# Moving the router's late operands out of the tenth weight slot, loading that slot earlier, and adding identity products in TensorE's pauses

## The chip, the cores and the metric

One Trainium2 chip, one core. The metric is the device time of one execution in microseconds (us). All times below are from one profiled execution of the kernel before, unless a median is named.

## What is computed

A hybrid decoder block on 512 tokens (16 meta tokens are put in front) of width 1024, all in float32. A gated linear attention and a causal convolution of 31 taps run side by side, are merged by gates and projected by `w_out`, and the result is added to the residual `h`. Then follows a mixture of experts with 64 experts in 8 groups of 8:

```python
g_prob = softmax(hn2 @ w_rg + b_rg);  g_w, g_idx = top_k(g_prob, 1)
e_logits = (hn2 @ w_re + b_re) of the chosen group
top_p, top_i = top_k(softmax(e_logits), 2)
weights = g_w * top_p / sum(top_p)
y = sum over the 2 experts of weights * ((silu(x @ w_gate[e]) * (x @ w_up[e])) @ w_down[e])
out = rmsnorm(h + y) * final_norm_g
```

Each expert has three matrices of 2 MB (gate, up, down), so the experts' weights are 192 transfers of 2 MB, and nearly every byte that the kernel reads is one of them.

## The kernel before

The kernel is written for the five engines by hand, one instruction stream each, tied by semaphores. A wait holds everything behind it on its engine. The tokens are four tiles of 128 rows (`NT = 4`).

**Weight slots.** Each engine sees one on-chip buffer, `arena`. The experts' weights go through ten slots of it (`WSLOTS`, 4096 words a partition each), in the order in which TensorE uses them. SyncE (SP) issues the loads (`expert_load(m)`, L450): loads 0 to 5 during the projections, loads 6 to 8 when the `w_out` matrix has been used, load 9 after two waits (L486 and L487), and load m from 10 on when TensorE has finished with the m-9th weight matrix:

```python
            sp.wait_ge(sem("onehot_ready"), 1)
            sp.wait_ge(sem("first_done"), 3)
            expert_load(9)
            for m in range(NSLOTS, 3 * NE):
                sp.wait_ge(sem("weights_used"), m - NSLOTS + 1)
                expert_load(m)
```

The tenth slot, `SC + 3 * D` up to `GTB`, is where the router keeps its small operands (logits, one-hots, `first_oh`, `Asum`, `big2` and others, handed out by `arr`). That is why load 9 waits for the routing.

**Routing.** VectorE (DVE) and TensorE (PE) work in two batches, tiles 0 and 1 (`b = 0`), tiles 2 and 3 (`b = 1`), while TensorE multiplies by `w_out` (`out_half`, L762), transposes `h` (`turn_h2`, L771) and computes logits (L786). `route(b)` on DVE picks the group and two experts: many small operations through the helpers `tt` (L1585) and `red` (L1588). It ends with `A[0]`, `A[1]` and `Asum = A[0] + A[1]` and signals `choice_ready` (L1627). `ranks(b)` on PE (L795 to L797) counts each token's place among those of its expert. `first_onehots(b)` on DVE turns these into the one-hot rows `first_oh` of experts 0 and 1 (L1638, then four of L1641), and `first_rows(b)` on PE (L804, 32 products) gathers the tokens of experts 0 and 1 with them. PE's counts for all experts (L831) come between `ranks(1)` and `first_rows(1)`.

**After the routing.** DVE works through the ranks, one-hots and weights, waits for `hn2_stored1`, and joins the gathered rows (`xT[0]`, L1715, in two halves of four). With the first half PE starts `gate(0)` (L855). Then `up(0)`, `slots_by_row` (L839), `gate(1)`, `up(1)` and so on follow; the rows of experts 2 and 3 come through an indirect transfer that needs the index table that DVE makes from `slots_by_row`.

**The normed rows.** ScalarE (ACT) writes the four tiles of `hn2` alternately to two places, `hn2[0]` at `SC` and `hn2[1]` at `SC + D`, which is `SB`. GpSimd (POOL) stores each to `hn_rows` in HBM (L1262). `hn2_stored1` reaches 32 when tiles 1 and 3, both from `hn2[1]`, have landed. POOL then waits for `hn2_stored0` and `hn2_stored1`, each at 32, and clears `xg` (L1281).

Of the kernel before, what the change touches and what calls it, by code (L numbers as in the profile page):

```python
# [34 lines left out]
P = 128  # L35
D = 1024
KT = D // P
T = 512
# [3 lines left out]
NT = T // P  # L42
# [4 lines left out]
NG, EPG = 8, 8  # L47
NE = NG * EPG
DE = 512
CAP = 64  # L50
# [11 lines left out]
def program(nc, x, meta, norm1_g, w_in, w_decay_up, b_decay, gla_norm_g, conv_w, conv_b, conv_ln_g,  # L62
            conv_ln_b, w_pw2, b_gate, w_out, norm2_g, w_rg, b_rg, w_re, b_re, w_eg, w_eu, w_ed,
            final_g, out):
    ALU = mybir.AluOpType
# [3 lines left out]
    with ctx:  # L69
        sems = {}  # L70

        def sem(name):
            if name not in sems:
                sems[name] = ctx.enter_context(nc.semaphore(name))
            return sems[name]
# [13 lines left out]
        PS = ctx.enter_context(nc.psum_tensor("PS", [P, 8, 512], FP))  # L89
# [12 lines left out]
        def view(at, n, pattern=None, parts=P, **kw):  # L102
            v = arena[0:parts, at:at + n]
            return v.rearrange(pattern, **kw) if pattern else v

        RING = take(3 * 4096)
        HNT = take(KT * L)
        UB = take(8 * 542)
        CV = take(8 * T)
# [7 lines left out]
        SB = take(D)  # L117
# [7 lines left out]
        PRM = take(320)  # L125
        IDN = take(P)
        ONE = take(P)
        MEAN = take(P)
# [32 lines left out]
        ident = view(IDN, P)  # L161
        ones = view(ONE, P)
        mean_w = view(MEAN, P)
        before = view(LTM, P)
        ss = view(SMALL, 8)
        rs = view(SMALL + 8, 8)
# [33 lines left out]
        xr = view(QF, NT * D, "p (i d) -> p i d", i=NT)  # L200
# [11 lines left out]
        def arr(n, pattern=None, **kw):  # L212
            at = rt[0]
            rt[0] += n
            assert rt[0] <= TH
            return view(at, n, pattern, **kw)
# [2 lines left out]

        oh = arr(32, "p (i g) -> p i g", i=NT)  # L220
        tb = arr(32, "p (i g) -> p i g", i=NT)
        eg = arr(32, "p (i g) -> p i g", i=NT)
        prod = arr(256, "p (i g e) -> p i g e", i=NT, g=NG)
        sel = arr(32, "p (i g) -> p i g", i=NT)
        sel2 = arr(32, "p (i g) -> p i g", i=NT)
        o12 = [arr(32, "p (i g) -> p i g", i=NT) for _ in range(2)]
        m4 = [arr(4) for _ in range(8)]
        first_oh = arr(NT * P, "p (i c) -> p i c", i=NT)
        first_rank = arr(8, "p (i e) -> p i e", i=NT)
        iota_low = arr(CAP)  # L230
        early = arr(NE)
        kept = [SC + 2 * D]

        def keep(n, pattern=None, **kw):
            at = kept[0]
            kept[0] += n
            assert kept[0] <= Z9
            return view(at, n, pattern, **kw)
# [6 lines left out]
        blk = keep(8)  # L245
        A2 = keep(512, "p (k c) -> p k c", k=2)
        A = [A2[:, k, :] for k in range(2)]
        Asum = arr(256)
        Ccnt = keep(NE)
        nx = keep(64)  # L250
        end = keep(64)
        start = keep(64)
        big2 = arr(512)
        OR = view(MID + D, 512)
        AB = view(MID + D + 512, 8 * (NE + 2))
        OR_over, AB_over = view(MID + 1536, 512), view(MID + 768, 128)
        ends = view(MID + D, 16 * NE, "p (b e) -> p b e", b=16)
        prod_over = view(PRM + 8, 256, "p (i e) -> p i e", i=NT)
        slots_of = view(PRM + 8, 256)
        desc8 = arr(8)  # L260
        be_f = keep(16)
        ones64 = keep(64)
        assert rt[0] <= TH
# [99 lines left out]
        n = 0  # L363
# [47 lines left out]
        def _(sp):  # L411
# [71 lines left out]
            expert_load(7)  # L483
            expert_load(8)

            sp.wait_ge(sem("onehot_ready"), 1)  # L486
            sp.wait_ge(sem("first_done"), 3)  # L487
            expert_load(9)

            for m in range(NSLOTS, 3 * NE):  # L490
# [5 lines left out]
            with sp.If(flag > 0):  # L496
                sp.wait_ge(sem("weights_used"), 3 * NE)
                with sp.Fori(0, NX) as i:
                    sp.wait_ge(sem("over_free"), i + 1)
                    e = sp.value_load(over_e[0:1, bass.ds(i, 1)], min_val=0, max_val=NE - 1)  # L500
# [23 lines left out]
        def _(pe):  # L524
# [46 lines left out]
            b = next_pair()  # L571
            pe.wait_ge(sem("first_values_loaded"), 16)
            for hf in range(2):
                pe.wait_ge(sem("xT_taken"), 4 + hf)
                pe.wait_ge(sem("xT_taken_act"), 3 + hf)
                for k in range(KT):
                    t = pe.matmul(PS[:, b + hf, 0:HALF], ring[0][:, k, 0:P], hnT[:, k, HALF * hf:HALF * hf + HALF],  # L577
                                  start=(k == 0), stop=(k == KT - 1))
            t.then_inc(sem("pair_done"), 1)
            pe.wait_ge(sem("prow_loaded"), 16 * 9)  # L580
            for a, (r0, n) in enumerate(((0, P), (P, 120), (PB, R_END))):
                t = pe.transpose(PS[:, 7, r0:r0 + n], prow[0:n, a, :], ident[0:n, 0:n])
# [66 lines left out]
            for j in range(2):  # L649
                w = chunk_ready(C_V + j)  # L650
                for i in range(NT):
                    b = next_single()
                    for k in range(KT):
                        t = pe.matmul(PS[:, b, :], hnT[:, k, P * i:P * i + P], w[:, k, :], start=(k == 0), stop=(k == KT - 1))  # L654
# [7 lines left out]
                b = next_single()  # L662
                for k in range(KT):
                    g = 32 * (k % 4)
                    t = pe.matmul(PS[g:g + 32, b, :], hnT[:, k, T - 16:T + META], w[:, k, :], start=(k < 4), stop=(k >= 4))
# [3 lines left out]
            for i in range(NT):  # L669
                t = pe.matmul(PS[:, 7, i:i + 1], sq_sum[:, P * i:P * i + P], mean_w[:, 0:1], start=True, stop=True)  # L670
# [60 lines left out]
            for b in range(NSLOT):  # L731
                n = C_GATES + b // 4
# [56 lines left out]
            def ranks(b):  # L789

                pe.wait_ge(sem("choice_ready"), b + 1)
                c = 2 * NE * b
                if b:
                    for i in range(2):
                        pe.matmul(PS[:, 7, c + NE * i:c + NE * i + NE], ones, early, start=(i == 0), stop=False)  # L795
                pe.matmul(PS[:, 7, c:c + 2 * NE], before, Asum[:, c:c + 2 * NE], start=(b == 0), stop=False)
                pe.matmul(PS[:, 7, c + NE:c + 2 * NE], ones, Asum[:, c:c + NE], start=False, stop=True).then_inc(sem("ranks_done"), 1)  # L797

            def first_rows(b):

                pe.wait_ge(sem("first_oh_ready"), b + 1)
                for k in range(KT):
                    for i in range(2 * b, 2 * b + 2):
                        t = pe.matmul(PS[:, 4 * b + k // 4, P * (k % 4):P * (k % 4) + P], xr[:, i, P * k:P * k + P], first_oh[:, i, :],  # L804
                                      start=(i == 2 * b), stop=(i == 2 * b + 1))
                    if k == KT - 1 or (b and k % 4 == 3):
                        t.then_inc(sem("first_done"), 1)
# [17 lines left out]
            logits(3)  # L825
            pe.wait_ge(sem("sgl_dve"), 24)
            first_rows(0)
            ranks(1)
            pe.wait_ge(sem("logits_taken"), NT)
            for m, v in enumerate((early, Asum[:, 2 * NE:3 * NE], Asum[:, 3 * NE:4 * NE])):  # L830
                t = pe.matmul(PS[:, 6, 128:128 + NE], ones, v, start=(m == 0), stop=(m == 2))  # L831
            t.then_inc(sem("counts_done"), 1)
            first_rows(1)

            def slots_by_row(bank, r, e, n):
# [112 lines left out]
            for i in range(NT):  # L948
                for e in range(2):
                    for g in range(2):  # L950
                        pe.matmul(PS[:, 2 * i + g, :], spread[e][CAP * g:CAP * g + CAP, P * i:P * i + P], ysb[e][CAP * g:CAP * g + CAP, :],  # L951
                                  start=(e == 0), stop=False)
# [371 lines left out]
        def _(dve):  # L1324
# [83 lines left out]
            n = 0  # L1408
# [21 lines left out]
            for h in range(H):  # L1430
                for c in range(NT + 1):
                    a, n = P * c, P if c < NT else META
# [151 lines left out]
            def tt(o, a, b, op):  # L1584
                link(dve.tensor_tensor(o, a, b, op))  # L1585
# [21 lines left out]
            def route(b):  # L1607

                two = slice(2 * b, 2 * b + 2)
                lgg = lg[:, two, 0:8]  # L1610
                lge = lg[:, two, 8:72].rearrange("p i (g e) -> p i g e", g=NG)
                oh4 = oh[:, two].rearrange("p i (g o) -> p i g o", o=1).to_broadcast([P, 2, NG, EPG])
                dve.wait_ge(sem("logits_taken"), 2 * b + 2)
                first_max(oh[:, two], lgg, m4[0], b)
                tt(prod[:, two], lge, oh4, ALU.mult)
                red(sel[:, two], prod[:, two].rearrange("p i g e -> p i e g"))
                first_max(o12[0][:, two], sel[:, two], m4[1], b)
                link(dve.scalar_tensor_tensor(out=sel2[:, two], in0=o12[0][:, two], scalar=-3e38, in1=sel[:, two], op0=ALU.mult, op1=ALU.add))
                first_max(o12[1][:, two], sel2[:, two], m4[2], b)
                cols = slice(2 * NE * b, 2 * NE * b + 2 * NE)  # L1620
                for k in range(2):
                    tt(A[k][:, cols].rearrange("p (i g e) -> p i g e", i=2, g=NG), oh4,
                       o12[k][:, two].rearrange("p i (o e) -> p i o e", o=1).broadcast_to([P, 2, NG, EPG]), ALU.mult)
                tt(Asum[:, cols], A[0][:, cols], A[1][:, cols], ALU.add)
                if b == 0:
                    tt(early, Asum[:, 0:NE], Asum[:, NE:2 * NE], ALU.add)
                dve.nop().then_inc(sem("choice_ready"), 1)  # L1627
                dve.tensor_tensor(eg[:, two], lgg, b3(m4[0][:, two], 8), ALU.subtract)
                link(dve.tensor_tensor(m4[3][:, two], m4[2][:, two], m4[1][:, two], ALU.subtract))
                dve.nop().then_inc(sem("weights_diff"), 1)  # L1630

            def first_onehots(b):

                dve.wait_ge(sem("ranks_done"), b + 1)
                two = slice(2 * b, 2 * b + 2)
                a4 = Asum.rearrange("p (i e) -> p i e", i=NT)[:, two, 0:2]
                r4 = PS[:, 7, 2 * NE * b:2 * NE * b + 2 * NE].rearrange("p (i e) -> p i e", i=2)[:, :, 0:2]
                link(dve.scalar_tensor_tensor(out=first_rank[:, two], in0=a4, scalar=-1000.0, in1=r4, op0=ALU.mult, op1=ALU.add))  # L1638
                for i in range(2 * b, 2 * b + 2):
                    for e in range(2):  # L1640
                        m = dve.tensor_scalar(first_oh[:, i, CAP * e:CAP * e + CAP], iota_low, first_rank[:, i, e:e + 1], rs[:, i:i + 1],  # L1641
                                              ALU.is_equal, ALU.mult)
                link(m)
                dve.nop().then_inc(sem("first_oh_ready"), 1)
# [249 lines left out]
```

## Time and profile before

| what | value |
|---|---|
| median of 3 executions | 1601.1 us (1599.56 to 1601.3) |
| profiled execution, its own time | 1600.63 us |
| its span, first to last instruction | 1598.8 us |
| mean granted TensorE clock | 0.994 of full |
| busy: PE / DVE / ACT / POOL | 1403.5 / 491.7 / 187.8 / 239.5 us |
| moved by DMA | 467.97 MB, mean 293 GB/s |

The span has two parts: the mixers up to about 603 us, in which TensorE is busy nearly all the time, and the experts, in which the weights stream in. The routing lies around the border of the two.

### The profile page before, as it was taken

The numbers are of one execution on the slowest core, as the hardware profiler recorded it, in microseconds if no ns is written. First come the engines' busy times: TensorE is split into PE (matmuls) and PEld (weight loads), VectorE is DVE, ScalarE is ACT, GpSimd is POOL, SyncE is SP. The second block draws the span as 40 slices with busy tenths as digits, with TensorE's granted clock in tenths as the row PEclk, the third lists the DMA queues.
The fourth block names the chain that finished last, engine by engine and source line by source line (L and its number), as shares of the span: only waits on it lengthen the run. The fifth ranks groups of instructions, "written<-read, shape, count | busy, mean of one in ns | idle before, by whom it ended". The sixth has DMA issues, their size and how long they took to land.

```text
span 1598.8 us, 18306 instructions
## 1 busy us (share of the span) xinstructions
PE 1403.5 (88%) x7838; PEld 810.2 (51%) x7838; DVE 491.7 (31%) x918; ACT 187.8 (12%) x368; POOL 239.5 (15%) x236
## 2 busy tenths in 40 slices
PE   8999999999999999999878778877877777777786
PEld 7888544555554456555444344444444444444442
DVE  2799977445322135311111110111111111111114
ACT  3004214222210011000000000000000000000001
POOL 1003803533220000111101101110110111111000
PEclk9999999999999999999999999999999999999999
DMA  7224221111118408999999999999999999999974
GB/s 221 73 86 159 74 84 53 53 53 53 53 53 293 188 31 361 408 424 424 424 426 423 425 424 426 426 424 426 424 424 425 425 424 426 425 426 425 425 307 183
DMA packets 72449, 467.97 MB, mean 293 GB/s; under 512 B 15004, under 2 KB 23512, under 8 KB 48303
## 3 DMA queue, kind: packets, MB, share of 16 engines
q1 hardware_dynamic: 62351, 456.38, 69.4%
q0 software_dynamic: 10000, 10.40, 1.9%
q8 instruction: 63, 1.03, 0.3%
q14 instruction: 19, 0.16, 0.0%
q10 hardware_dynamic: 16, 0.00, 0.0%
HBM read 466.33 MB, written 24.64 MB: 307 GB/s over the span
## 4 chain that ended last, share of the span: by engine, by line
PE 50%; DMA 47%; DVE 2%; issue 1%; ACT 0%; POOLq 0%; POOL 0%; SPq 0%; DVEq 0%; ACTq 0%
DMA arena<-w_ed 20%; PE PS L637 16%; DMA arena<-w_eg 15%; DMA arena<-w_eu 12%; PE PS L561 8%; PE PS L855 7%; PE PS L762 3%; PE PS L654 3%; PE PS L870 3%; PE PS L698 2%; PE PS L536 1%; PE PS L951 0%; PE PS L955 0%; PE PS L720 0%; PE PS L577 0%
## 5 line engine op out<-in xcount | busy, mean ns | idle before, releaser
L855 PE MATMUL PS<-arena 128*64 128x256 f32 x4096 | 496.5, 393 | 101.9 <-DMA arena<-w_eg 80.3
L855 PEld LDWEIGHTS PS<-arena 128*64 128x64 f32 x4096 | 302.9, 135 | 296.9 <-issue 130.9
L870 PE MATMUL PS<-arena 128*64 128x512 f32 x1024 | 233.3, 596 | 63.7 <-DMA arena<-w_ed 63.7
L637 PE MATMUL PS<-arena 128*128 128x512 f32 x576 | 251.4, 593 | 0.7 <-ACT arena L1002 0.7
L1800 DVE COPY arena<-PS 128x256 f32<-128x256 f32 x64 | 27.2, 425 | 536.9 <-PE PS L864 536.7
L870 PEld LDWEIGHTS PS<-arena 128*64 128x64 f32 x1024 | 79.6, 136 | 189.6 <-issue 186.7
L637 PEld LDWEIGHTS PS<-arena 128*128 128x128 f32 x576 | 108.0, 190 | 128.4 <-issue 127.1
L1417 DVE SCALAR_TENSOR_TENSOR arena<-arena 128x512 f32<-128x512 f32 x240 | 167.1, 773 | 0.0
L1277 POOL DMA_INDIRECT y_rows<-arena,to_rows x62 | 62.1, 1002 | 681.5 <-ACT arena L1141 672.7
L561 PE MATMUL PS<-arena 128*128 128x264 f32 x608 | 136.3, 386 | 0.0
L561 PEld LDWEIGHTS PS<-arena 128*128 128x128 f32 x608 | 115.4, 190 | 20.1 <-issue 0.4
L1737 DVE SCALAR_TENSOR_TENSOR arena<-arena,PS 128x256 f32<-128x256 f32 x64 | 26.9, 421 | 241.8 <-ACT arena L1148 241.8
L1148 ACT ACTIVATE arena<-PS 128x256 f32<-128x256 f32 x64 | 24.6, 384 | 621.1 <-PE PS L855 621.1
L1141 ACT ACTIVATE arena<-PS 128x512 f32<-128x512 f32 x64 | 38.2, 597 | 273.5 <-PE PS L870 267.1
L762 PE MATMUL PS<-arena 128*128 128x512 f32 x128 | 56.2, 594 | 1.7 <-DVEq L1552 1.7
L1269 POOL DMA_INDIRECT arena<-hn_rows,idx_pair x31 | 32.7, 1053 | 156.8 <-PE PS L846 140.2
L1209 POOL TENSOR_TENSOR arena<-arena 128x528 f32<-128x528 f32 x4 | 35.9, 9015 | 134.6 <-ACT arena L1011 134.6
L654 PE MATMUL PS<-arena 128*128 128x512 f32 x128 | 55.8, 594 | 0.0
L1494 DVE COPY_PREDICATED arena<-masks,PS 128x512 f32<-128x512 uint8 x32 | 23.5, 735 | 76.2 <-PE PS L698 62.4
L1804 DVE TENSOR_TENSOR arena<-PS,arena 128x1024 f32<-128x1024 f32 x31 | 38.0, 1225 | 14.2 <-PE PS L846 14.1
L654 PEld LDWEIGHTS PS<-arena 128*128 128x128 f32 x128 | 24.2, 190 | 31.3 <-issue 30.5
L762 PEld LDWEIGHTS PS<-arena 128*128 128x128 f32 x128 | 23.9, 190 | 30.2 <-issue 27.7
(227 smaller groups left out, 834.1 us busy)
## 6 DMA issues: line engine op xcount, KB each, us to landing
arena<-w_eg SPq DMA_DIRECT2D x64, 2048.0 KB, 47.5
arena<-w_eu SPq DMA_DIRECT2D x64, 2048.0 KB, 46.8
arena<-w_ed SPq DMA_DIRECT2D x64, 2048.0 KB, 47.1
arena<-w_in SPq DMA_DIRECT2D x10, 2048.0 KB, 7.8
arena<-w_in SPq DMA_DIRECT2D x8, 1024.0 KB, 9.5
y_rows<-arena SPq DMA_DIRECT2D x8, 512.0 KB, 12.0
arena<-w_pw SPq DMA_DIRECT2D x2, 2048.0 KB, 7.8
arena<-w_out SPq DMA_DIRECT2D x2, 2048.0 KB, 16.4
```

What stands on the lines that cost most here:

```text
L561: t = pe.matmul(PS[0:rows, b + hf, 0:HALF], w[:, k, cols], hnT[:, k, HALF * hf:HALF * hf + HALF], start=(k == 0), stop=(k == KT - 1))
L637: t = pe.matmul(PS[:, b, :], w[:, k, P * c:P * c + P], moving[:, k, 0:T], start=(k == 0), stop=(k == KT - 1))
L654: t = pe.matmul(PS[:, b, :], hnT[:, k, P * i:P * i + P], w[:, k, :], start=(k == 0), stop=(k == KT - 1))
L762: t = pe.matmul(PS[:, b, :], GT[:, k, P * i:P * i + P], w[:, k, :], start=(k == 0), stop=(k == KT - 1))
L855: t = pe.matmul(PS[CAP * g:CAP * g + CAP, bank, 256 * a:256 * a + 256], xv[:, k, col0:col0 + CAP], w[:, k, g], start=(k == 0), stop=(k == ...
L870: t = pe.matmul(PS[CAP * g:CAP * g + CAP, 6 + e, :], hT[e][:, j % 2, j // 2, :], w[:, j, 512 * g:512 * g + 512], start=(j == 0), stop=(j = ...
L1141: act.activation(ysb[e], PS[:, 6 + e, :], ACT.Copy).then_inc(sem(f"y_taken{e}"), 1)
L1209: pool.tensor_tensor(Bf[:, h, :], Bf[:, h, :], glu_t[h], ALU.add).then_inc(sem("decay_taken"), 1)
L1269: pool.indirect_dma_start(xg, None, hn2_d, bass.IndirectOffsetOnAxis(ap=idx_pair[:, i:i + 1], axis=0), bounds_check=T - 1, oob_is_err=Fals ...
L1277: pool.indirect_dma_start(y_d, bass.IndirectOffsetOnAxis(ap=to_rows[:, n:n + 1], axis=0), ysb[e], None, bounds_check=4 * T - 1, oob_is_err ...
L1417: m = dve.scalar_tensor_tensor(out=cv[:, d, :], in0=U[:, d, t:t + T], scalar=cw(t, d), in1=cv[:, d, :], op0=ALU.mult, op1=ALU.add)
L1804: dve.tensor_tensor(xT[i % 2], PS[:, 0:2, :].rearrange("p a (k t) -> p (a k) t", k=4), norm2_pk.rearrange("p (k o) -> p k o", o=1).to_broa ...
```

## The change

- `first_oh` becomes two buffers: batch 0 in a spare piece behind the fifth slot (`SPARE`), batch 1 at `SB + 768`, the last quarter of `hn2[1]`. `Asum`, `big2`, `eg`, `m4`, `early`, `iota_low`, `first_rank` and `desc8` get places outside the tenth slot.
- Since `first_oh[1]` lies in `hn2[1]`, `first_onehots(1)` waits on DVE for `hn2_stored1 >= 32` ahead of its four one-hots.
- Load 9 waits for `weights_diff >= 2`, which DVE signals at the end of `route(1)`, in place of `onehot_ready` and `first_done >= 3`.
- `route(b)` forms `Asum` from the sum of the two small one-hots, signals `choice_ready`, and makes `A[0]` and `A[1]` behind that.
- `keep_warm(n)`, n products of the identity with itself into an unused PSUM bank: seven behind `first_rows(0)`, two behind the counts.

```diff
-        first_oh = arr(NT * P, "p (i c) -> p i c", i=NT)
-        first_rank = arr(8, "p (i e) -> p i e", i=NT)
-        iota_low = arr(CAP)
-        early = arr(NE)
+        m4 = [view(PRM + 168 + 4 * i, 4) for i in range(8)]
+        SPARE = HNT + 12288
+        assert SPARE + 336 <= CV + 8 * T
+        first_oh = [view(SPARE, 2 * P, "p (i c) -> p i c", i=2), view(SB + 768, 2 * P, "p (i c) -> p i c", i=2)]
+        iota_low = view(SPARE + 256, CAP)
...
-        Asum = arr(256)
+        Asum = [view(PRM + 8, 2 * NE), view(MEAN, 2 * NE)]
+        early = keep(NE)
...
-        big2 = arr(512)
+        big2 = view(SB, 512)
...
-            sp.wait_ge(sem("onehot_ready"), 1)
-            sp.wait_ge(sem("first_done"), 3)
+            sp.wait_ge(sem("weights_diff"), 2)
             expert_load(9)
...
+            def keep_warm(n):
+                for _ in range(n):
+                    pe.matmul(PS[:, 2, 0:P], ident, ident, start=True, stop=True)
...
             first_rows(0)
+            keep_warm(7)
             ranks(1)
             pe.wait_ge(sem("logits_taken"), NT)
-            for m, v in enumerate((early, Asum[:, 2 * NE:3 * NE], Asum[:, 3 * NE:4 * NE])):
+            for m, v in enumerate((early, Asum[1][:, 0:NE], Asum[1][:, NE:2 * NE])):
                 t = pe.matmul(PS[:, 6, 128:128 + NE], ones, v, start=(m == 0), stop=(m == 2))
             t.then_inc(sem("counts_done"), 1)
+            keep_warm(2)
             first_rows(1)
...
+                tt(sel2[:, two], o12[0][:, two], o12[1][:, two], ALU.add)
+                tt(Asum[b].rearrange("p (i g e) -> p i g e", i=2, g=NG), oh4, expert(sel2), ALU.mult)
+                if b == 0:
+                    tt(early, Asum[0][:, 0:NE], Asum[0][:, NE:2 * NE], ALU.add)
+                dve.nop().then_inc(sem("choice_ready"), 1)
                 for k in range(2):
-                    tt(A[k][:, cols].rearrange("p (i g e) -> p i g e", i=2, g=NG), oh4,
-                       o12[k][:, two].rearrange("p i (o e) -> p i o e", o=1).broadcast_to([P, 2, NG, EPG]), ALU.mult)
-                tt(Asum[:, cols], A[0][:, cols], A[1][:, cols], ALU.add)
-                if b == 0:
-                    tt(early, Asum[:, 0:NE], Asum[:, NE:2 * NE], ALU.add)
-                dve.nop().then_inc(sem("choice_ready"), 1)
+                    tt(A[k][:, cols].rearrange("p (i g e) -> p i g e", i=2, g=NG), oh4, expert(o12[k]), ALU.mult)
...
                 link(dve.scalar_tensor_tensor(out=first_rank[:, two], in0=a4, scalar=-1000.0, in1=r4, op0=ALU.mult, op1=ALU.add))
+                if b:
+                    dve.wait_ge(sem("hn2_stored1"), 32)
                 for i in range(2 * b, 2 * b + 2):
```

## Rows read from the trace of the kernel before

**Rows 1.** The page, the span in 40 slices of 40 us: DMA and what it moved.
```profile
DMA  7224221111118408999999999999999999999974
GB/s 221 73 86 159 74 84 53 53 53 53 53 53 293 188 31 361 408 424 424 424 426 423 425 424 426 426 424 426 424 424 425 425 424 426 425 426 425 425 307 183
```

**Rows 2.** Waits of PE from 700 to 1570 us: total us, times, longest.
```profile
PE PS L855 <- DMA arena<-w_eg: 80.3, 51, 2.4
```

**Rows 3.** Timeline of SP's issues: start us, us, engine, line.
```profile
602.86 0.43 SPq L450 DMA_DIRECT2D arena<-w_eg  x1
621.05 0.33 SPq L450 DMA_DIRECT2D arena<-w_eu  x1
624.79 0.33 SPq L450 DMA_DIRECT2D arena<-w_ed  x1
...
651.49 0.33 SPq L450 DMA_DIRECT2D arena<-w_eu  x1
657.33 0.33 SPq L450 DMA_DIRECT2D arena<-w_ed  x1
660.76 0.33 SPq L450 DMA_DIRECT2D arena<-w_eg  x1
```

**Rows 4.** Windows: busy us of each engine, then TensorE clock, DMA share, GB/s.
```profile
603.00:620.00 17.00, 14.33 (x111) 14.00 (x111) 12.32 (x47) 4.59 (x13) 2.07 (x3) 0.90 0.97 398
620.00:622.00 2.00, 2.00 (x19) 1.54 (x20) 1.43 (x6) 0.00 (x0) 0.00 (x0) 1.00 0.05 16
...
652.00:654.00 2.00, 2.00 (x30) 1.68 (x31) 0.76 (x5) 0.00 (x0) 0.00 (x0) 1.00 1.01 308
...
658.00:660.00 2.00, 2.00 (x12) 0.68 (x10) 0.67 (x2) 0.00 (x0) 0.00 (x0) 1.00 0.88 254
...
700.00:1560.00 860.00, 698.73 (x4932) 387.37 (x4932) 108.67 (x206) 55.95 (x114) 86.05 (x85) 1.00 0.99 419
```

**Rows 5.** Timeline 600 to 622 us: start, us, engine, line, operation, [idle before].
```profile
607.28 3.78 PE L804 MATMUL PS<-arena 128*128 128x128 f32 x32
...
608.32 0.57 POOL L1262 DMA_DIRECT2D hn_rows<-arena  x1 [1.54 <-ACT arena L1125]
...
611.73 1.15 DVE L1585 TENSOR_TENSOR arena<-arena 128x16 f32<-128x16 f32 x4
...
613.42 0.69 DVE L1585 TENSOR_TENSOR arena<-arena 128x512 f32<-128x512 f32 x1
...
613.94 0.83 PE L831 MATMUL PS<-arena 128*128 128x64 f32 x6
614.22 0.16 DVE L1638 SCALAR_TENSOR_TENSOR arena<-arena,PS 128x4 f32<-128x4 f32 x1
614.41 0.98 DVE L1641 TENSOR_SCALAR arena<-arena 128x64 f32<-128x64 f32 x4
...
615.51 5.47 PE L804 MATMUL PS<-arena 128*128 128x128 f32 x32 [0.74 <-DVEq L1644]
...
618.89 0.95 POOL L1281 MEMSET arena<- 128x1024 f32 x1 [10.00 <-DMA hn_rows<-arena]
...
619.32 1.13 DVE L1715 SCALAR_TENSOR_TENSOR arena<-PS,arena 128x128 f32<-128x128 f32 x4
620.90 1.10 PEld L855 LDWEIGHTS PS<-arena 128*64 128x64 f32 x12
```

**Rows 6.** The tile hn_rows, 560 to 620 us: its four stores, issue to landing.
```profile
DMA to landing us min/median/max: 3.0/3.1/10.5
```

**Rows 7.** DMA queues from 608.3 to 612 us: packets, MB, share of engines.
```profile
q1 hardware_dynamic: 113, 1.59, 102.7%
```

**Rows 8.** The same, 612 to 618 us.
```profile
q1 hardware_dynamic: 136, 1.97, 77.1%
q0 software_dynamic: 135, 0.52, 21.5%
```

**Rows 9.** Windows around the second batch: columns as in rows 4.
```profile
616.00:620.00 4.00, 4.00 (x24) 4.00 (x24) 3.54 (x13) 0.00 (x0) 0.95 (x1) 0.60 0.93 397
```

More of the change, by code:

```diff
@@ L221, in program @@
         tb = arr(32, "p (i g) -> p i g", i=NT)
-        eg = arr(32, "p (i g) -> p i g", i=NT)
+        eg = view(PRM + 136, 32, "p (i g) -> p i g", i=NT)
         prod = arr(256, "p (i g e) -> p i g e", i=NT, g=NG)
@@ L226, in program @@
         o12 = [arr(32, "p (i g) -> p i g", i=NT) for _ in range(2)]
-        m4 = [arr(4) for _ in range(8)]
-        first_oh = arr(NT * P, "p (i c) -> p i c", i=NT)
-        first_rank = arr(8, "p (i e) -> p i e", i=NT)
-        iota_low = arr(CAP)
-        early = arr(NE)
+        m4 = [view(PRM + 168 + 4 * i, 4) for i in range(8)]
[3 more added lines that the diff above has]
+        iota_low = view(SPARE + 256, CAP)
+        first_rank = view(SPARE + 320, 8, "p (i e) -> p i e", i=NT)
+        desc8 = view(SPARE + 328, 8)
         kept = [SC + 2 * D]
@@ L259, in program @@
         slots_of = view(PRM + 8, 256)
-        desc8 = arr(8)
         be_f = keep(16)
@@ L795, in ranks @@
                         pe.matmul(PS[:, 7, c + NE * i:c + NE * i + NE], ones, early, start=(i == 0), stop=False)
-                pe.matmul(PS[:, 7, c:c + 2 * NE], before, Asum[:, c:c + 2 * NE], start=(b == 0), stop=False)
-                pe.matmul(PS[:, 7, c + NE:c + 2 * NE], ones, Asum[:, c:c + NE], start=False, stop=True).then_inc(sem("ranks_done"), 1)
+                pe.matmul(PS[:, 7, c:c + 2 * NE], before, Asum[b], start=(b == 0), stop=False)
+                pe.matmul(PS[:, 7, c + NE:c + 2 * NE], ones, Asum[b][:, 0:NE], start=False, stop=True).then_inc(sem("ranks_done"), 1)
+            def keep_warm(n):
+                for _ in range(n):
+                    pe.matmul(PS[:, 2, 0:P], ident, ident, start=True, stop=True)
             def first_rows(b):
@@ L803, in first_rows @@
                     for i in range(2 * b, 2 * b + 2):
-                        t = pe.matmul(PS[:, 4 * b + k // 4, P * (k % 4):P * (k % 4) + P], xr[:, i, P * k:P * k + P], first_oh[:, i, :],
+                        t = pe.matmul(PS[:, 4 * b + k // 4, P * (k % 4):P * (k % 4) + P], xr[:, i, P * k:P * k + P], first_oh[b][:, i - 2 * b, :],
                                       start=(i == 2 * b), stop=(i == 2 * b + 1))
@@ L1620, in route, with expert @@
                 cols = slice(2 * NE * b, 2 * NE * b + 2 * NE)
-                for k in range(2):
-                    tt(A[k][:, cols].rearrange("p (i g e) -> p i g e", i=2, g=NG), oh4,
-                       o12[k][:, two].rearrange("p i (o e) -> p i o e", o=1).broadcast_to([P, 2, NG, EPG]), ALU.mult)
-                tt(Asum[:, cols], A[0][:, cols], A[1][:, cols], ALU.add)
-                if b == 0:
-                    tt(early, Asum[:, 0:NE], Asum[:, NE:2 * NE], ALU.add)
-                dve.nop().then_inc(sem("choice_ready"), 1)
+                def expert(v):
+                    return v[:, two].rearrange("p i (o e) -> p i o e", o=1).to_broadcast([P, 2, NG, EPG])
+                tt(sel2[:, two], o12[0][:, two], o12[1][:, two], ALU.add)
[3 more added lines that the diff above has]
+                dve.nop().then_inc(sem("choice_ready"), 1)
+                for k in range(2):
+                    tt(A[k][:, cols].rearrange("p (i g e) -> p i g e", i=2, g=NG), oh4, expert(o12[k]), ALU.mult)
                 dve.tensor_tensor(eg[:, two], lgg, b3(m4[0][:, two], 8), ALU.subtract)
@@ L1635, in first_onehots @@
                 two = slice(2 * b, 2 * b + 2)
-                a4 = Asum.rearrange("p (i e) -> p i e", i=NT)[:, two, 0:2]
+                a4 = Asum[b].rearrange("p (i e) -> p i e", i=2)[:, :, 0:2]
                 r4 = PS[:, 7, 2 * NE * b:2 * NE * b + 2 * NE].rearrange("p (i e) -> p i e", i=2)[:, :, 0:2]
                 link(dve.scalar_tensor_tensor(out=first_rank[:, two], in0=a4, scalar=-1000.0, in1=r4, op0=ALU.mult, op1=ALU.add))
+                if b:
+                    dve.wait_ge(sem("hn2_stored1"), 32)
                 for i in range(2 * b, 2 * b + 2):
                     for e in range(2):
-                        m = dve.tensor_scalar(first_oh[:, i, CAP * e:CAP * e + CAP], iota_low, first_rank[:, i, e:e + 1], rs[:, i:i + 1],
+                        m = dve.tensor_scalar(first_oh[b][:, i - 2 * b, CAP * e:CAP * e + CAP], iota_low, first_rank[:, i, e:e + 1], rs[:, i:i + 1],
                                               ALU.is_equal, ALU.mult)
```

## The prediction, on record before the changed kernel ran

> **What bounds the kernel now.** I read the page's 40 slices first. From the fifteenth slice on the DMA engines move some 424 GB/s slice after slice [rows 1]; from 700 to 1560 us the mean is 419 GB/s at a share of 0.99 [rows 4]. The waits of PE in that time say the same from the other side: PE waits 51 times for a gate matrix, 80.3 us in all [rows 2]. So the expert part is a stream of 2.1 MB transfers, about 4.93 us each (2.097 MB at 425 GB/s, an estimate), and its end is its beginning plus its bytes, plus each hole in it. Work on PE after 700 us is worth nothing. What counts is when the stream begins and which holes it has.
>
> For the holes I took windows. It runs at 398 GB/s from 603 to 620, nearly stands still from 620 to 622 (share 0.05), is thin from 652 to 654 (308 GB/s) and from 658 to 660 (254 GB/s) [rows 4]. Against 425 GB/s the last two are worth 0.55 us (850 - 616 KB) and 0.8 us (850 - 508 KB). SP's issues name the cause: load 9 goes out at 621.05, when loads 6 to 8, issued by 602.86, have run dry; load 10 at 624.79 with the end of `gate(0)`; load 15 at 651.49; load 16 at 657.33; load 17 at 660.76 [rows 3]. From load 16 on PE is the faster one: from 700 to 1560 us it is busy 698.73 of 860 us [rows 4], 12.0 of the 14.8 us that an expert's three transfers take, so the queue fills and stays full. The last hole stands right ahead of load 16. **The end of the kernel is therefore the issue of load 16 plus a fixed amount**, and load 16 hangs on PE's chain: `first_rows(1)`, `gate(0)`, `up(0)`, `slots_by_row`, the index table, the transfer of the next rows, `gate(2)`. An earlier load 9 alone moves no issue of that chain.
>
> **The change, part by part.**
>
> *Load 9.* It goes out when `route(1)` ends, about 613.5 in place of 621.05 [rows 3]. Loads 6 to 8 end near 620.1, load 9 follows without a hole and is through at about 625.0. The hole at 620 closes, 2.2 us with the 1.2 us that an issue needs until its first bytes. Load 10 still waits for `gate(0)`, so this gain is kept only if `gate(0)` ends before about 623.8; else a hole opens behind load 9.
>
> *The new wait.* This is the dear part. DVE now waits for `hn2_stored1` at 32 ahead of the four L1641 of the second batch. POOL waits for that count too, and the trace shows when it came: the store of tile 3 is issued at 608.32, and the memset that waits for it begins at 618.89 after 10.00 us of idle time put to `hn_rows` [rows 5]. The four stores take 3.0 us at least and 10.5 at most to land [rows 6]; this one is the slow one, since it runs beside loads 6 to 8. Its bytes are all in the window from 612 to 618 (q0, 0.52 MB beside 1.97 MB of q1 [rows 8]); from 608.3 to 612 q1 has the engines alone [rows 7]. An earlier load 9 stands behind loads 6 to 8 in q1 and changes neither. In the old kernel the wait stood ahead of L1715 at 619.32, where it cost nothing.
>
> The sum: DVE starts L1641 at 618.9 in place of 614.41 [rows 5], +4.5. Four take 0.98, the hand-over to PE 0.12 (615.39 to 615.51), so `first_rows(1)` starts at 620.0. It has 32 products: 3.78 us for those of batch 0 at the full clock, 5.47 for those of batch 1 [rows 5], when the granted clock from 616 to 620 was 0.60, a mix of full and half [rows 9]. PE now stands idle from about 614.7 to 620.0, longer than the pauses that came before that low stretch, so I do not take the full rate. Bounds: 3.78 and twice that, 7.56. I take 5.47, the nearest row: it ends at 625.5. DVE meanwhile has its 3.93 us from the end of L1641 (615.39) to L1715 (619.32) and then 1.13 for the first half of `xT[0]`: 619.9 + 3.93 + 1.13 = 625.0. `gate(0)` starts at the later, 625.5, against 620.98 (615.51 + 5.47): **+4.5 us**. With the full clock DVE would set it, +4.0; with the half clock throughout, 627.6, +6.6. The store's count may have come as early as 618.0, the end of its bytes: 0.9 less, 3.1 at the lowest.
>
> POOL's memset (0.95 us [rows 5]) is released by the same count as the four L1641. I cost this meeting at nothing; if DVE stood behind it, 0.95 more, so 7.5 is the upper bound. The Trainium skill ("SBUF — State Buffer", "Who interferes with whom") says that a DVE `tensor_scalar` in a two-port mode and a GpSimd operation exclude one another for a whole instruction; by that rule the sum would be 4.5 + 0.95 = 5.4 us, and no row here shows these two meeting.
>
> *What waits behind it.* On DVE, `big2`, rank, one-hots, weights and L1715, all counted above. On PE, `first_rows(1)` and with it loads 10 and on: load 10 goes out at 629.3. On the stream that makes a hole from 625.0 to 630.5; against load 9's old end (622.2 + 4.93 = 627.1) the stream is 3.4 us late there already, whatever follows. Loads 15 and 16 go out 4.5 us later, at 656.0 and 661.8, as nothing between `gate(0)` and them waits for a weight (loads 2 to 8 are in by 620), and the thin places come back at the same distance. So the whole 4.5 us reaches the end.
>
> *The choice.* The four L1585 that end it take 1.15 us [rows 5], some 0.29 each; three wide ones give way to a narrow and a wide one: `choice_ready` 0.3 to 0.4 us earlier. The two products `A[k]`, about 0.6 us, go behind it, ahead of the 0.69 us product at 613.42 and of L1638 [rows 5]. Net, DVE reaches L1638 about 0.2 us later. Both hide under the 4.5 us wait; without it they would cost 0.2 us.
>
> *Identity products.* A 128x128 product takes 0.118 us (3.78 / 32 [rows 5]): seven are 0.83 us, two are 0.24. The seven lie between 611.06, the end of `first_rows(0)`, and 613, when PE has no choice yet; the two behind the counts, which end at 614.77 [rows 5]. With 5 us of pause still behind them I give them no effect on the clock; their gain at most is the 1.7 us between 5.47 and 3.78, of which DVE's 625.0 lets 0.5 through. Batch 0 has the same rearrangement in time that PE spends on `w_out`, and its `first_oh` has no new wait: nothing.
>
> **The time.** The profiled execution took 1600.6; plus 4.5 is 1605.1. The median of the runs shown is 0.5 higher, so 1605.6, 0.28% above before; I say 1605.5. About 0.2%, 3.2 us, is what a measurement of this kernel can tell from no change.
>
> **Rivals.**
>
> *The wait is free* (same). The count comes before DVE asks. Then `gate(0)` would be set by DVE: L1715 now ends at 620.45, with the 0.2 us from `A[k]` 620.65, against 620.98. So even with a full clock only 0.3 us come out: about 1600.3 (1600.8 by the median). Against it stand the 10.5 us of landing. Chance 0.06.
>
> *The store goes earlier* (same). In 612 to 618 its packets alternate one to one with q1's (135 and 136 [rows 8]). Had they done so from 609 on, the same 6 us would end at 615 and the count come near 615.5 to 616; the shift would be 1.1 to 1.6 us, the time 1601.7 to 1602.7. Against it: 113 packets of q1 and none of q0 until 612 [rows 7]. Chance 0.08. The Trainium skill ("DMA: Bandwidth & Descriptors", "Queues, rings and completion order") says that each engine goes round the queues that have work, a packet at a time; this case is what that rule gives if the store's work is there at once.
>
> *The delay is taken up* (same). Something between `gate(0)` and load 16 has slack that I do not see and the hole at load 10 is shorter than 3.2 us: 1601 to 1603.5. Chance 0.04.
>
> *The stream closes up* (faster). `gate(0)` ends by 623.8, load 10 follows load 9 without a hole, and PE's chain is early enough for loads 15 and 16. That gives 2.2 + 0.55 + 0.8 = 3.5 us: 1597. It decides only if PE is a full microsecond earlier than now, where DVE allows 0.3. Chance 0.05.
>
> *My forecast*: 0.77, with its own range 3.1 to 7.5 us, 1603.7 to 1608.6. Nearly all of it is slower by over 0.2% (0.76; 0.01 to same). Same: 0.06 + 0.08 + 0.04 + 0.01 = 0.19. Faster: 0.05. The range from 1602.0 to 1608.5 holds the forecast and the upper part of the two middle rivals.
>
> **What would show it.** DVE idle some 4.4 us ahead of the second batch's L1641, released by the store; L1641 at about 618.9; `first_rows(1)` from 620.0, 3.8 to 7.6 us; load 9 issued near 613.5, load 10 near 629.3, loads 15 and 16 near 656 and 662; no hole at 620 but one of 5 us from 625; the last weight 4.5 us later. The forecast is wrong if the store lands before 616, or if load 16 goes out within 3 us of 657.33.

## The result, and the profile after

| | before | changed |
|---|---|---|
| median | 1601.1 us (7 runs, 1599.56 to 1602.89) | 1606.63 us (7 runs, 1605.4 to 1607.27) |
| ratio | | 1.0032, 95% interval 1.0023 to 1.0042 |
| profiled execution, span | 1600.63, 1598.8 | 1607.27, 1605.5 |
| granted TensorE clock | 0.994 | 0.989 |

The changed kernel is slower by 0.32% (5.5 us between the medians), where 0.28% was forecast. The mechanism is the forecast one. Its terms were not all of the right size. All executions here and below ran in the chip's fast state; a ratio is an estimate of its own, with its interval, and can differ a little from the quotient of two medians.

SP's issues, to be held beside [rows 3]. The line numbers have moved: `expert_load` is L452, `gate` and `up` L862, `first_rows` L809, the identity products L802, the one-hots L1653, `xT[0]` L1727, POOL's store L1269 and its memset L1288.

```profile
603.80 0.43 SPq L452 DMA_DIRECT2D arena<-w_eg  x1
614.51 0.33 SPq L452 DMA_DIRECT2D arena<-w_eu  x1
632.48 0.33 SPq L452 DMA_DIRECT2D arena<-w_ed  x1
...
657.57 0.33 SPq L452 DMA_DIRECT2D arena<-w_eu  x1
663.39 0.33 SPq L452 DMA_DIRECT2D arena<-w_ed  x1
```

The lines are loads 8, 9, 10, 15 and 16. Load 8 is issued 0.94 us later than in [rows 3], before anything of the routing's second batch has run. Over the profiled executions of this study, where it was not held back, it lies between 602.39 and 605.12, so distances below are counted from it. From load 8 to load 9 the changed kernel needs 10.7 us in place of 18.2: the load is early, as meant. From load 8 to load 16 it needs 59.6 in place of 54.5.

The same windows as in [rows 4], moved to where the holes now are:

```profile
603.00:620.00 17.00, 12.01 (x104) 11.70 (x104) 8.17 (x32) 4.79 (x13) 1.12 (x2) 0.93 0.96 384
620.00:625.00 5.00, 3.03 (x14) 3.03 (x15) 4.05 (x11) 0.00 (x0) 0.94 (x1) 0.50 1.01 433
625.00:631.00 6.00, 6.00 (x42) 5.02 (x43) 2.81 (x11) 0.00 (x0) 0.00 (x0) 0.75 0.10 41
631.00:633.00 2.00, 2.00 (x22) 1.22 (x20) 0.00 (x0) 0.00 (x0) 0.00 (x0) 1.00 0.00 0
```

The hole at 620 is gone, and one of nearly 8 us begins at about 625.7: load 9 has ended, and load 10 waits for `gate(0)`. The granted clock from 620 to 625 is 0.50, the lower of its two levels.

The timeline around the wait, beside [rows 5]:

```profile
609.25 0.57 POOL L1269 DMA_DIRECT2D hn_rows<-arena  x1 [1.54 <-ACT arena L1132]
...
611.84 1.73 PE L802 MATMUL PS<-arena 128*128 128x128 f32 x14
...
615.30 0.16 DVE L1648 SCALAR_TENSOR_TENSOR arena<-arena,PS 128x4 f32<-128x4 f32 x1
620.57 1.29 DVE L1653 TENSOR_SCALAR arena<-arena 128x64 f32<-128x64 f32 x4 [5.12 <-DMA hn_rows<-arena]
620.59 0.94 POOL L1288 MEMSET arena<- 128x1024 f32 x1 [10.76 <-DMA hn_rows<-arena]
621.97 6.70 PE L809 MATMUL PS<-arena 128*128 128x128 f32 x32 [6.20 <-DVEq L1656]
...
625.90 1.13 DVE L1727 SCALAR_TENSOR_TENSOR arena<-PS,arena 128x128 f32<-128x128 f32 x4 [0.15 <-PE PS L809]
628.60 1.57 PE L862 MATMUL PS<-arena 128*64 128x256 f32 x12
```

DVE is ready at 615.5 and stands still for 5.12 us; the brackets name the store. POOL starts 0.02 us after DVE, on the same count. PE stands still for 6.20 us and then needs 6.70 us for what took 5.47 [rows 5]. The store's landing and the queue that carries it, beside [rows 6] and [rows 8]:

```profile
DMA to landing us min/median/max: 2.9/3.1/11.2
```

```profile
q0 software_dynamic: 133, 0.52, 21.2%
```

The second line is the window from 612.94 to 618.94. The store is issued 0.93 us later here (609.25 against 608.32), so this is the stretch that [rows 8] show for the old kernel, and it moved the same 0.52 MB. The bytes were not slower as a whole. What came late is the very end: q0 has a single packet after 619.9, 10.65 us behind the issue, and the old kernel none after 618.5, 10.2 us behind its own.

### The profile page after: what moved, and what is told of

The parts are those of the page before. It is cut to its first block, busy times and chain, and to the rows that moved or that the text cites. A ratio compares the mean times of both kernels' runs of the same rounds, so it can differ in the third digit from the quotient of the medians.

```text
span 1605.5 us, 18344 instructions
## 1 busy us (share of the span) xinstructions
PE 1410.5 (88%) x7856; PEld 815.1 (51%) x7856; DVE 492.4 (31%) x920; ACT 187.8 (12%) x368; POOL 239.2 (15%) x236
## 4 chain that ended last, share of the span: by engine, by line
PE 50%; DMA 48%; DVE 1%; issue 0%; ACT 0%; POOL 0%; POOLq 0%; SPq 0%; DVEq 0%; ACTq 0%
DMA arena<-w_ed 20%; PE PS L638 15%; DMA arena<-w_eg 15%; DMA arena<-w_eu 12%; PE PS L562 8%; PE PS L862 7%; PE PS L763 3%; PE PS L655 3%; PE PS L877 3%; PE PS L699 2%; DMA hn_rows<-arena 1%; PE PS L537 1%; PE PS L958 0%; PE PS L962 0%; PE PS L721 0%
## 5 line engine op out<-in xcount | busy, mean ns | idle before, releaser
L862 PE MATMUL PS<-arena 128*64 128x256 f32 x4096 | 496.3, 393 | 96.9 <-DMA arena<-w_eg 75.0
L862 PEld LDWEIGHTS PS<-arena 128*64 128x64 f32 x4096 | 302.8, 135 | 291.6 <-issue 126.6
```

The costliest lines, as they stand in the source:

```text
L862: t = pe.matmul(PS[CAP * g:CAP * g + CAP, bank, 256 * a:256 * a + 256], xv[:, k, col0:col0 + CAP], w[:, k, g], start=(k == 0), stop=(k == ...
```

## The experiments

All twelve kernels that were run after the result are listed here. "gate(0)" and "load 16" are distances in us from the issue of load 8 in the profiled execution (where load 8 was held back, from load 6's plus 0.85, their usual distance). Each ratio is to the kernel before, run on the same chip.

| kernel | ratio (95% interval) | gate(0) | load 16 |
|---|---|---|---|
| before | 1 | 18.0 | 54.5 |
| changed | 1.0032 (1.0023 to 1.0042) | 24.8 | 59.6 |
| e1, wait taken out | 0.9995 (0.9986 to 1.0004) | 18.0 | 54.4 |
| e2, before plus the wait | 1.0031 (1.0019 to 1.0042) | 22.7 | 59.2 |
| e3, changed, no products | 1.0027 (1.0017 to 1.0038) | 24.1 | 60.5 |
| e4, changed, loads 7 and 8 held | 1.0006 (0.9997 to 1.0015) | 17.9 | 54.3 |
| e5, e1, no products | 0.9995 (0.9986 to 1.0004) | 18.2 | 54.6 |
| e6, e1, load 9 late | 0.9999 (0.999 to 1.0008) | 18.0 | 54.4 |
| e7, changed, 48 products | 1.0049 (1.0035 to 1.0063) | 25.8 | 62.0 |
| e8, changed, memset later | one execution, 1605.55 us | 23.7 | 60.1 |
| e9, changed, 26 products | 1.0033 (1.0021 to 1.0044) | 23.2 | 59.5 |
| e10, e1, store and xT first | 0.9988 (0.9979 to 0.9997) | 16.0 | 52.1 |
| e11, e10, places ahead | 0.9993 (0.9984 to 1.0002) | 16.0 | 54.0 |
| e12, e10, load 8 not held | 0.9988 (0.9979 to 0.9997) | 17.6 | 54.0 |

**e1: the change without its wait.**

```diff
-        first_oh = [view(SPARE, 2 * P, "p (i c) -> p i c", i=2), view(SB + 768, 2 * P, "p (i c) -> p i c", i=2)]
+        first_oh = [view(SPARE, 2 * P, "p (i c) -> p i c", i=2)] * 2
...
-        big2 = view(SB, 512)
+        big2 = view(SC, 512)
...
-                    dve.wait_ge(sem("hn2_stored1"), 32)
+                    dve.wait_ge(sem("first_done"), 1)
```

DVE also waits for `hn2_stored0` ahead of `big2`, and POOL's memset waits until `big2` has been read.

> The changed kernel, with the second batch's one-hots in the first batch's buffer (free once first_rows(0) is done, some 3 us earlier) and big2 in hn2[0], so that nothing ahead of the one-hots waits for tile 3's store; POOL clears xg when big2 has been read. If the wait for the store is the cause, gate(0) starts at about 620.5 to 621 as in the kernel before, L1641's counterpart starts within 0.3 us of the end of the counts, and the time is 1599.5 to 1601.5. If something else in the change costs the 5.5 us (the reordering, the identity products, load 9 running beside the store), the time stays at 1605 or more.

Median 1601.2 us. PE's rows:

```profile
615.93 3.84 PE L809 MATMUL PS<-arena 128*128 128x128 f32 x32 [0.82 <-DVEq L1657]
...
621.12 7.47 PE L862 MATMUL PS<-arena 128*64 128x256 f32 x64 [1.36 <-DVE arena L1730]
```

The whole loss is gone, and nothing is won. `first_rows(1)` runs at the full rate, 1.6 us faster than in the kernel before, and yet `gate(0)` starts at the old distance: now DVE (`xT[0]`, L1730) is what PE waits for. That is the bound which the rival "the wait is free" named.

**e2: the wait alone, put into the kernel before.**

```diff
+                if b:
+                    dve.wait_ge(sem("hn2_stored1"), 32)
                 for i in range(2 * b, 2 * b + 2):
```

> The kernel before with the one added wait, hn2_stored1 >= 32 ahead of the second batch's one-hots, and nothing else of the change. If the wait is the whole cause: 1605.5 to 1607.5, as the changed kernel, though load 9 goes out only after first_rows(1), near 627, and the stream stands still from 620 to 628. If the early load 9 is worth its 2.2 us also beside the wait, this one is slower than the changed kernel by about that: 1608 to 1609. If the wait is not the cause: 1601.

Median 1606.12 us. Loads 9 and 16, and the wait:

```profile
626.50 0.33 SPq L450 DMA_DIRECT2D arena<-w_eu  x1
...
662.91 0.33 SPq L450 DMA_DIRECT2D arena<-w_ed  x1
```

```profile
619.66 1.29 DVE L1643 TENSOR_SCALAR arena<-arena 128x64 f32<-128x64 f32 x4 [3.79 <-DMA hn_rows<-arena]
```

One added line costs what the whole change costs. Load 9 goes out 12 us later than in the changed kernel, and the ratios agree within their intervals, so the early load returned nothing that can be measured beside the wait. In this profile `gate(0)` is 4.7 us late and load 16 is 4.7 us late: the delay goes through undiminished.

**e3: no identity products.** Both `keep_warm` calls are taken out of the changed kernel.

> The changed kernel without its nine identity products. By my sum they have no effect, since about 5 us of idle time follow them: 1606 to 1607.5, first_rows(1) between 5.5 and 7.6 us. If they hold the clock up, first_rows(1) takes 7.5 us and the time rises by 0.5 to 1 us. If they cost something in PE's order, the time falls.

Median 1606.1 us, `first_rows(1)` 6.36 us against 6.70. They neither held the clock through this pause nor cost anything that the ratios show.

**e4: the store beside one load.**

```diff
             expert_load(6)
+            sp.wait_ge(sem("weights_diff"), 2)
             expert_load(7)
             expert_load(8)
-
-            sp.wait_ge(sem("weights_diff"), 2)
             expert_load(9)
```

> The changed kernel with loads 7 and 8 held back with load 9 until route(1) has ended (about 613.5), so that tile 3's store shares the queues with load 6 alone. If the store is slow because it runs beside three loads, it lands some 3 to 4 us after its issue, by 613, the wait in first_onehots(1) costs nothing, and gate(0) starts near 621. The stream then has a hole from 608 to 615, and loads 7 to 15 follow without one; load 16 would start near 659.5 behind them, so the time is 1600.5 to 1602.5 although the stream began 7 us later. If the store is slow by itself, the wait stays and the time is 1607 or more.

Median 1603.28 us, ratio 1.0006. The landing times of the four stores, and the stream in the hole that was made:

```profile
DMA to landing us min/median/max: 2.9/3.1/3.4
```

```profile
609.00:612.00 3.00, 3.00 (x29) 3.00 (x28) 2.52 (x15) 1.10 (x5) 0.39 (x1) 1.00 0.45 175
612.00:615.00 3.00, 2.64 (x22) 2.31 (x21) 2.57 (x10) 1.39 (x7) 0.56 (x1) 1.00 0.41 76
```

The same wait in the same place costs nothing when the store lands in 3.4 us. What made the wait dear is that the store ran beside loads 7 and 8. Two loads held back by 11 us leave the time at most 0.15% above before. They are not quite free: I expected 1602.5 us at most, and in the profile load 190, the last but one, goes out 914.1 us after load 8's usual place against 912.8 in the kernel before, although load 16 is not later. Where that 1.3 us arises I have not separated.

**e5 and e6: what the two other parts are worth without the wait.** e5 is e1 without the products; e6 is e1 with load 9 behind its old two waits.

> e1_no_wait without its nine identity products. In e1_no_wait the clock stayed at its full level through first_rows(1) (3.84 us for 32), where the kernel before had 5.47. If the products did that, first_rows(1) takes some 5.5 us again, but DVE's work ahead of gate(0) covers all of it but 0.3 us: 1601 to 1602 against 1601.2. If they are worth their full 1.7 us: 1602.9. If the full clock was chance: no change, and first_rows(1) 3.8 us.

> e1_no_wait with load 9 issued as in the kernel before, behind onehot_ready and first_done at 3. If load 16 sets the end, load 9 may start 6 us later without a change: 1600.8 to 1601.8, within 0.05% of e1_no_wait. If the stream's hole at 620 counts, 1 to 2 us slower than e1_no_wait.

Medians 1600.8 and 1601.22 us. In e5 `first_rows(1)` takes 5.47 us again; in e1, e4 and e6, which have the products, 3.84. The granted clock of e1 and then e5:

```profile
615.00:618.00 3.00, 2.18 (x19) 2.07 (x19) 2.67 (x7) 0.00 (x0) 0.00 (x0) 1.00 1.04 444
```

```profile
615.00:618.00 3.00, 2.17 (x11) 2.17 (x12) 2.67 (x7) 0.00 (x0) 0.00 (x0) 0.70 1.04 444
```

So with the wait gone the products do hold the clock through the short pauses, in these profiles, but the 1.6 us end on PE's new wait for DVE. The early load 9 is worth nothing measurable either.

**e7 and e9: filling PE's pause.** In the changed kernel `keep_warm(2)` becomes `keep_warm(48)`, then `keep_warm(26)`.

> The changed kernel with 48 identity products instead of two behind the counts, 5.7 us at 0.118 us each, which fill PE's pause for the store nearly to its end. If the low clock after the pause is part of the loss, first_rows(1) takes 3.8 us instead of 6.4 to 6.7, gate(0) starts when DVE is ready, 0.8 to 1.6 us earlier, and the time is 1604.8 to 1606. If the clock plays no part: 1606.6, or later if the products run past the one-hots.

Median 1609.18 us, a miss of mine:

```profile
614.26 10.94 PE L802 MATMUL PS<-arena 128*128 128x128 f32 x96
```

The 48 products are 96 matmul records and take 10.94 us, 0.228 each. They ran 4 us past the one-hots. The run priced the product; e9 repeated the question with a number that fits.

> The changed kernel with 26 identity products behind the counts. The run with 48 showed that one takes 0.228 us (10.94 us for 48), not 0.118, and that they ran 4 us past the one-hots. 26 take 5.9 us and end just before them. If the low clock after the pause costs what the windows show, first_rows(1) takes 3.8 us, gate(0) starts 1 to 1.6 us earlier than in the changed kernel and the time is 1605 to 1606. If not, 1606.6.

Median 1607.28 us, ratio 1.0033, so the expected gain did not come. The rows show where it went:

```profile
623.24 3.84 PE L809 MATMUL PS<-arena 128*128 128x128 f32 x32 [0.79 <-DVEq L1656]
...
628.33 7.47 PE L862 MATMUL PS<-arena 128*64 128x256 f32 x64 [1.25 <-DVE arena L1727]
```

`first_rows(1)` has its full rate and `gate(0)` starts 1.6 us nearer to load 8 than in the changed kernel. Then comes `gate(2)`. First e9, then the changed kernel, from 654 to 657:

```profile
654.00:657.00 3.00, 3.00 (x19) 1.67 (x16) 0.12 (x1) 0.00 (x0) 0.59 (x1) 0.56 1.00 416
```

```profile
654.00:657.00 3.00, 3.00 (x30) 1.88 (x28) 0.41 (x1) 0.00 (x0) 0.88 (x1) 1.00 1.02 433
```

In e9 the clock is low behind PE's pause ahead of `gate(2)`, as it was in the kernel before; in the changed kernel's profile it was not. Load 16 has the same distance in both. Nor is it a fixed trade between the two pauses: e2, e3 and e8 had the low clock behind both. The full rate at `gate(2)` stands in the changed kernel's profile alone, among fourteen.

**e8: POOL's memset out of DVE's way.** The memset waits for `first_oh_ready` at 2.

> The changed kernel with POOL's clearing of xg held until the second batch's one-hots are made. In the changed kernel the four one-hots took 1.29 us beside that memset (one of them 1006 ns) and 0.98 in the kernel before. If the memset held DVE up, they take 0.98 here, right after the same wait, and gate(0) comes at most 0.3 us earlier; if the slow one belongs to the wait itself, they still take 1.29.

```profile
618.77 0.98 DVE L1654 TENSOR_SCALAR arena<-arena 128x64 f32<-128x64 f32 x4 [4.73 <-DMA hn_rows<-arena]
...
619.97 0.95 POOL L1289 MEMSET arena<- 128x1024 f32 x1 [11.55 <-DVEq L1657]
```

The four one-hots take 0.98 us again; beside the memset they took 1.29 in the changed kernel, e2, e3, e7 and e9. The memset's company costs 0.31 us. `gate(0)` comes 1.1 us nearer to load 8 than in the changed kernel; the other 0.8 is a store that landed in 10.8 us in place of 11.2 and a `first_rows(1)` of 6.30 us in place of 6.70, which this edit does not explain.

**e10 to e12: a version slightly faster than both.** e10 is e1 with load 8 behind the second choice, `A[0]` and `A[1]` of the second batch moved behind the one-hots, load 9 behind those, and `xT[0]` made next, ahead of the ranks and weights:

```diff
+            sp.wait_ge(sem("choice_ready"), 2)
             expert_load(8)
-            sp.wait_ge(sem("weights_diff"), 2)
+            sp.wait_ge(sem("tenth_free"), 1)
             expert_load(9)
...
             first_onehots(1)
+            dve.wait_ge(sem("first_half_rows"), 1)
+            choices(1)
+            dve.nop().then_inc(sem("tenth_free"), 1)
+            tt(ab3[:, :, 0:NE], A8, each(slot, NE), ALU.mult)
+            dve.wait_ge(sem("hn2_stored1"), 32)
+            for hf in range(2):
+                dve.wait_ge(sem("first_done"), 2 + hf)
...
```

> e1_no_wait with three moves: load 8 waits for the second choice, so that tile 3's store runs beside two loads; DVE makes xT[0] right behind the one-hots, before the ranks and weights; A[0] and A[1] of the second batch come behind the one-hots, and load 9 behind them. If PE's chain to load 16 sets the end, gate(0) starts at PE's end of first_rows(1), about 619 in place of 621, and the time is 1599 to 1599.8, 1.5 to 2 us under e1_no_wait. If the store now sets it (it must have landed by 616), or the held load opens a hole that stays, 1601 or more.

Median 1599.41 us, ratio 0.9988: faster than before, by less than the 0.2% that I took for the limit, though the interval leaves 1 out.

> e10_store_first with load 8 issued at once behind loads 6 and 7, and DVE's new order kept. If the held load is what let xT[0] be made early, the store lands about 11 us after its issue again, DVE waits for it ahead of the first half of xT[0] until 619.5, gate(0) starts near 620.7 in place of 619.0, and the time is 1600.4 to 1601.2, about as e1_no_wait. If DVE's order alone brought the gain: 1599.4.

Median 1599.7 us, the same ratio. DVE's rows for `xT[0]`, the first half in e10 and then both halves in e12:

```profile
617.43 1.13 DVE L1722 SCALAR_TENSOR_TENSOR arena<-PS,arena 128x128 f32<-128x128 f32 x4 [0.71 <-PE PS L809]
```

```profile
619.06 2.16 DVE L1721 SCALAR_TENSOR_TENSOR arena<-PS,arena 128x128 f32<-128x128 f32 x8 [2.58 <-DMA hn_rows<-arena]
```

The mechanism went as expected: with load 8 held the store lands in 8.2 us and hinders nobody; without, in 10.7, and DVE waits 2.58 us for it. PE's chain is 1.9 us later at load 16 (54.0 against 52.1), but the time is the same. Loads 190 and 191, in the kernel before, e10 and e12:

```profile
1515.62 5.26 SPq L450 DMA_DIRECT2D arena<-w_ed  x2
```

```profile
1515.53 5.25 SPq L452 DMA_DIRECT2D arena<-w_ed  x2
```

```profile
1515.26 5.26 SPq L452 DMA_DIRECT2D arena<-w_ed  x2
```

From load 8's place that is 912.76, 912.52 and 912.49 us. Of the 2.4 us by which e10 leads the kernel before at load 16, 0.2 is left there. With load 16 this early the chain no longer decides, and both end together. What does decide there I have not separated.

**e11** is e10 with `overflow_places` in front of the first hidden rows.

> e10_store_first with the overflow places (13 operations, 4.3 us on DVE) done in DVE's pause before the first hidden rows, not in the chain behind the index table. DVE is then no longer last ahead of gate(2); the transfer of the next rows is, which lands 10 us after its issue. I expect gate(2) some 0.5 us earlier and the time 0.3 to 0.6 us under e10_store_first; if the transfer was the later one all along, no change.

Median 1600.32 us, a miss. The places did not fit into DVE's pause: the index table came 1.1 us later and with it the transfer of the next rows (POOL's issue at 632.03 against 630.89). `gate(2)`, e10 and then e11:

```profile
644.10 5.12 PE L862 MATMUL PS<-arena 128*64 128x256 f32 x32 [1.84 <-DVE arena L1828]
```

```profile
644.75 6.49 PE L862 MATMUL PS<-arena 128*64 128x256 f32 x32 [1.32 <-DVE arena L1829]
```

It starts 0.65 us later and takes 1.37 longer at a granted clock that stayed low (0.50 from 647 to 650, against 1.00 in e10). Together, less the 0.1 us by which e11's load 6 went out later, they are the 1.9 us at load 16.

## Why the prediction was right, and where its steps missed

**The bound and the mechanism** hold. The wait alone makes the loss (e2), taking it out removes the loss (e1), and a quick store removes it with the wait in place (e4). That load 16 sets the end explains e1 to e9: load 9 may be early or late, and the time follows load 16's distance. In the profiles the "fixed amount" from load 16 to load 190 is 858.1 to 859.0 us, in all kernels but two: 859.8 in e4, where loads 7 and 8 are held, and 860.4 in e10, where PE's chain is 2.4 us ahead of the old kernel's.

**The new wait** was given 4.5 us. From load 8, L1641 moved from 11.55 to 16.77, +5.2. The other 0.7 is the store: it took 11.2 us to land, and the sum has the 10.5 of [rows 6]. The prediction says that "an earlier load 9 stands behind loads 6 to 8 in q1 and changes neither". Where load 9 went out late the store took 10.5 (before), 10.4 (e2) and 10.8 us (e6); where early, 10.6 to 11.4 (e1, e3, e5, e7, e8, e9) and 10.7 (e12). The two groups overlap, so the early load may lengthen the landing, and it is not shown. In the changed kernel only the store's very end was late.

**POOL's memset** was costed at nothing with an upper bound of 0.95; it cost 0.31 (e8). The Trainium skill ("SBUF — State Buffer", "Who interferes with whom") has a `tensor_scalar` in a two-port mode and a GpSimd operation exclude one another for a whole instruction. The meeting is real, and one of the four one-hots took 1006 ns where the median is 310, but the four together grew by a third of the memset's length, and that is the figure to use here.

**`first_rows(1)`** was given 5.47 us from a range of 3.78 to 7.56 and took 6.70. PE's pause was 6.2 us, not 5.3, and the low clock lasted longer than after the short pauses of before (0.50 throughout 620 to 625, against 0.60 for 616 to 620 [rows 9]). This is the term of the sum that was most too small, by 1.2 us.

**`gate(0)`** was therefore some 6.7 us late in the profile, not 4.5: 5.2 + 0.3 + 1.2. At load 16 it was 5.1, and the difference is a term that the sum did not have. `gate(2)` in the kernel before, in the changed kernel and in e2:

```profile
646.01 5.44 PE L855 MATMUL PS<-arena 128*64 128x256 f32 x32 [1.91 <-DVE arena L1804]
```

```profile
653.68 3.84 PE L862 MATMUL PS<-arena 128*64 128x256 f32 x32 [2.38 <-DVE arena L1816]
```

```profile
651.61 5.42 PE L855 MATMUL PS<-arena 128*64 128x256 f32 x32 [1.32 <-DVE arena L1806]
```

The 1.6 us that the changed kernel gained there are luck: in every other kernel's profile these 32 took 5.12 to 6.49 us. Where they took 5.4, the delay of `gate(0)` reached load 16 in full, as forecast: 4.7 and 4.7 in e2, 6.1 and 6.0 in e3, 5.7 and 5.6 in e8. What that luck did to the median is open: no other execution of the changed kernel was traced, and e3, whose profile had none of it, has a median of 1606.1 against 1606.63. Without it the profile's 6.7 us would still lie inside the forecast's range. Load 190 of the changed kernel is 5.8 us late (918.6 from load 8 against 912.8): 5.1 was there at load 16, and 0.7 came behind it. With the 0.94 us at load 8 this is the 6.7 us by which the last product behind a weight starts later (1573.48 against 1566.80).

**The hole** was forecast from 625.0 to 630.5 and ran from 625.7 to 633.4, for the same reasons.

**The identity products** were priced at 0.118 us. That is the price of a record, and a product is two: the seven took 1.73 us (x14), not 0.83, and each `first_rows` has 16 products in 32 records, not 32 products. Both stayed inside PE's pauses, so the sum did not feel it; e7 did. "I give them no effect on the clock" holds beside the wait (e3) and fails without it (e5), where it is worth nothing in time, as the 0.3 us that DVE allows had said.

**The choice**: DVE reached L1638 0.2 us later by the sum, 0.14 by the rows (11.36 to 11.50 from load 8).

The rivals: "The store goes earlier" and "The wait is free" are excluded by the wait's 5.12 us, "The delay is taken up" and "The stream closes up" by load 16. The upper half of the forecast's own range was needed for the clock and the store; the memset took a third of its share.

## What to carry to other kernels

An operand moved into a buffer that another engine is still storing inherits that store's landing, and the landing is not the 3 us of a quiet moment but that of the queue beside it; look how long the slowest of the same transfers took, and who already waits for it. In a stream-bound kernel find the last issue that compute decides: here a transfer issued earlier ahead of it was worth nothing, while a stall on the chain to it was paid in full, and once the chain was early enough (e10) a further 1.9 us of it was worth nothing either. When several engines feed one start, ask who comes second before paying for the first: here the 1.6 us that TensorE won in e1 went into a wait of 1.36 us for VectorE. And compare terms over several profiles before trusting one: the changed kernel's own trace hid 1.6 us of the delay.

## What the runs showed of the hardware

- A store of 512 KB from POOL lands in 3.1 us alone, 3.4 with one 2 MB load ahead of it that was nearly through (e4), 8.1 and 8.2 with two (e11, e10), and 10.4 to 11.4 with three. With two or three loads ahead its first bytes came only some 3.7 us after its issue: in the kernel before, q0 had no packet in the engines from 608.3 to 612 [rows 7], while in e4 it moved 0.52 MB in the same stretch. From 612 to 618 q0 moved 135 packets beside q1's 136 [rows 8]. Its packets are the smaller ones, 3.9 KB against 14.5 on average, so at equal turns it had a fifth of the bytes. The Trainium skill ("DMA: Bandwidth & Descriptors", "Queues, rings and completion order") has an engine take turns between queues packet by packet; by that rule the trace agrees from 612 on, and ahead of it shows no turns.
- Beside a POOL memset of 0.95 us, released by the same semaphore, four DVE `tensor_scalar` operations took 1.29 us in place of 0.98 in every one of five kernels; with the memset held back (e8) they took 0.98.
- A float32 product of the 128x128 identity is two matmul records; 48 took 10.94 us, 0.228 each.
